# A hybrid decoder layer on eight cores: loads of the last stage reordered, own buffers for one inverse batch, four rows moved between two cores

### Which function is being tuned?

```python
u = rmsnorm(h, attn_pre_norm[l])
q_g, k_g, v_g, a_g, b_g, z_g, q_s, k_s, v_s = jnp.split(u @ w_in[l], split_idx, axis=-1)
y_g = gated_deltanet(q_g, k_g, v_g, a_g, b_g, z_g, gdn_conv_w[l], gdn_A_log[l], gdn_dt_bias[l], gdn_norm_w[l])
y_s = stick_breaking(q_s, k_s, v_s, sb_norm_w[l])
mix = jnp.concatenate([y_g, y_s], axis=-1) @ w_out[l]
h = h + rmsnorm(mix, attn_post_norm[l])
f = conv_glu_ffn(rmsnorm(h, ffn_pre_norm[l]), w_ffn_up[l], ffn_conv_w[l], ffn_conv_b[l], w_ffn_down[l])
h = h + rmsnorm(f, ffn_post_norm[l])
```

```python
A = jnp.where(strict, jnp.einsum("bhnid,bhnjd->bhnij", kb, kc) * decay, 0.0)
T = lax.linalg.triangular_solve(eye + A, eye, left_side=True, lower=True, unit_diagonal=True)
v_new = u_n - w_n @ S;  o = qd_n @ S + qk_n @ v_new;  S = S * gl_n + kd_n^T @ v_new
```

### What was edited?

Three things. The own rows of arms f and d become 490 and 330 (486 and 334 before); the sum of rows ahead of arm c stays. In arm a's first stage the last batch of inverses uses `w_row` and `front_k` in place of `blk` and `inv`, its load no longer waits for the store of the batch before, and the list scheduler gets other assumed durations and other priorities. In arm a's last stage all eight row units are loaded before x and the tables, the tables are split into three that come before the first up units and three after them (awaited by a semaphore of their own), and ScalarE and VectorE convert the first four up units after the squares and the residual sum.

```diff
 ARMS = [
-    Arm("f", [486], False, [(0, 4)], [(0, 4)], [(0, 4)]),
+    Arm("f", [490], False, [(0, 4)], [(0, 4)], [(0, 4)]),
...
-    Arm("d", [334], False, [(0, 2), (2, 4), (4, 7), (7, 10)], [(0, 3), (3, 7), (7, 10)], [(7, 10), (4, 7), (2, 4), (0, 2)]),
+    Arm("d", [330], False, [(0, 2), (2, 4), (4, 7), (7, 10)], [(0, 3), (3, 7), (7, 10)], [(7, 10), (4, 7), (2, 4), (0, 2)]),
...
+SPLIT_ARMS = ("a",)
...
+    LATE = len(BATCHES) - 1 if arm.tag in SPLIT_ARMS else None
...
+        if SPLIT:
+            TAKES.update({
...
+            "a": {"PE": "SP A3 T5 X2 F1 V T2 T1 FO OT KS T3 O A1 T4 P QN2",
+                  "DVE": "D P V KS XS F1 SP X2 OT SIL A2 CV WS1 FO A3 WS H SILQ CVQ A1 TO U QN2",
+                  "ACT": "X1 T1 SIL T5 T2 F1 P WS1 T3 WS FO X2 XS A2 T4 A3 O SILQ",
+                  "POOL": "ZF C2 A2 TR O CW XS X1 FO ZO SE ZC TRO QN2 F1 QN1 WS",
+                  "SP": "MS WL1 LB LX SI FL SO C2 XL C SPILL WL LC ST"}}
...
-            add(("LB", i), ("MS", c1 - 1), ("SI", i - 1) if i else ("X2", min(4, NT - 1), 1))
+            add(("LB", i), ("MS", c1 - 1), ("XS", NT - 1) if i == LATE else ("SI", i - 1) if i else ("X2", min(4, NT - 1), 1))
...
+        def blk_of(i):
+            return w_row if i == LATE else blk
+
+        def inv_of(i):
+            return flat_front if i == LATE else inv
...
-                    if i:
+                    if i == LATE:
+                        sp.wait_ge(front_ps, NC)
+                        sp.wait_ge(u_ok, NT - BLOCKS[0][1])
+                    elif i:
                         sp.wait_ge(inv_out[i - 1], 32)
...
-        consts = [(ident, ident_d), (post_row, post_v.partition_broadcast(P)), (pre_row, pre_v.partition_broadcast(P)),
-                  (conv_w, conv_w_d), (conv_b, conv_b_d), (ffn_row, ffn_v.partition_broadcast(P))]
-        N_CONST = 16 * len(consts)
+        consts = [(post_row, post_v.partition_broadcast(P)), (pre_row, pre_v.partition_broadcast(P)), (ident, ident_d)]
+        late_consts = [(conv_w, conv_w_d), (conv_b, conv_b_d), (ffn_row, ffn_v.partition_broadcast(P))]
+        N_CONST, N_LATE = 16 * len(consts), 16 * len(late_consts)
...
-            for n in range(2, RAW):
+            for n in range(2, KT):
                 load_w(n)
             sp.dma_start(x[:], h0[MAX_ROWS - W:].rearrange("(r p) d -> p r d", p=P)).then_inc(x_in, 16)
             for tile, dram in consts:
                 sp.dma_start(tile[:], dram).then_inc(const_in, 16)
-            for n in range(RAW, NU):
+            for n in range(KT, KT + 4):
+                load_w(n)
+            for tile, dram in late_consts:
+                sp.dma_start(tile[:], dram).then_inc(late_in, 16)
+            for n in range(KT + 4, NU):
                 load_w(n)
...
-            for n in range(2, KT + 4):
+            for n in range(2, KT):
                 hi(n)
             act.wait_ge(row_ok, KT)
             for r in range(R):
                 own_squares(0, r)
                 squares(0, acc[r][:].rearrange("p a b -> p (a b)"), r)
+            for n in range(KT, KT + 4):
+                hi(n)
...
-            for n in range(2, KT + 4):
+            for n in range(2, KT):
                 lo(n)
             dve.wait_ge(const_in, N_CONST)
...
+            for n in range(KT, KT + 4):
+                lo(n)
             for r in range(R):
                 for e in range(2):
                     dve.wait_ge(uh_ok, 2 * r + e + 1)
```

More of the change, by code:

```diff
@@ L181, in schedule @@
     def schedule():
-        COLS = [0.40 + 0.0020 * (COLUMNS - j) * (j + 1) for j in range(COLUMNS)]
+        SPLIT = arm.tag in SPLIT_ARMS
+        COL_AT, COL_PER = (0.47, 0.0024) if SPLIT else (0.40, 0.0020)
+        LAP = 0.12 if SPLIT else 0.1
+        COLS = [COL_AT + COL_PER * (COLUMNS - j) * (j + 1) for j in range(COLUMNS)]
         TAKES = {
@@ L207, in schedule @@
             "P": [("ACT", 1.3)], "Q": [("ACT", 1.1)]}
-        RANK = {
[5 rows of a table removed]
+        if SPLIT:
+            TAKES.update({
+                "CW": [("POOL", 0.4)], "C2": [("SP", 5.0), ("DMA", 2.0), ("LAG", 2.0), ("POOL", 1.2)],
+                "WS": [("ACT", 1.0), ("DVE", 1.4)], "X1": [("ACT", 1.2), ("POOL", 1.0)],
+                "XS": [("ACT", 1.1), ("POOL", 2.4)], "X2": [("PE", 0.6), ("ACT", 0.5), ("DVE", 0.75)],
+                "H": [("DVE", 0.3)], "CV": [("DVE", 2.3)], "CVQ": [("DVE", 1.4)], "SIL": [("ACT", 0.6), ("DVE", 0.6)],
+                "A1": [("PE", 0.7), ("DVE", 0.55)], "A2": [("ACT", 2.0), ("DVE", 0.6), ("POOL", 2.2)],
+                "A3": [("PE", 0.7), ("DVE", 0.8), ("ACT", 1.0)], "TR": [("POOL", 0.85)],
+                "F1": [("PE", 1.2), ("ACT", 0.4), ("DVE", 1.4), ("POOL", 4.0)],
[6 rows of a table added]
+                "QN1": [("POOL", 2.0)], "QN2": [("PE", 0.8), ("DVE", 0.5), ("POOL", 1.3)], "TRO": [("POOL", 0.85)],
+                "ZO": [("POOL", 0.5)], "ZF": [("POOL", 0.6)], "P": [("ACT", 0.95)], "Q": [("ACT", 0.8)]})
+        RANKS = {
[10 rows of a table added]
+        RANK = RANKS.get(arm.tag, RANKS[None])
         RANK = {engine: {kind: n for n, kind in enumerate(kinds.split())} for engine, kinds in RANK.items()}
@@ L218, in share_time @@
             per = 2 if what[0] == "P" and what[2] == AB else 3
-            return KT * per / SHARES * max(0.11, 0.00046 * w)
+            return KT * per / SHARES * max(0.11, (0.00048 if SPLIT else 0.00046) * w)
         def takes(what):
@@ L230, in takes @@
             if kind == "FO":
-                return ([("PE", 0.8), ("ACT", 0.5)], [("PE", 0.8), ("ACT", 0.9), ("POOL", 1.0)], [("PE", 0.4), ("DVE", 1.0)])[what[2]]
+                if not SPLIT:
+                    return ([("PE", 0.8), ("ACT", 0.5)], [("PE", 0.8), ("ACT", 0.9), ("POOL", 1.0)], [("PE", 0.4), ("DVE", 1.0)])[what[2]]
+                return ([("PE", 1.3), ("ACT", 0.5)], [("PE", 1.3), ("ACT", 0.9), ("POOL", 1.6)], [("PE", 1.0), ("DVE", 1.0)])[what[2]]
             if kind == "U":
@@ L368, in schedule, with rank_of @@
                   "T1": ("t", 1), "T4": ("t", 1), "T5": ("t", 1)}
+        def rank_of(what):
+            if what[0] == "Q":
+                return "P"
+            if SPLIT and what[0] in ("WS", "WL") and what[1] < NL:
+                return what[0] + "1"
+            return what[0]
         lines = {}
@@ L372, in schedule @@
                 if engine not in ("DMA", "LAG"):
-                    lines.setdefault((engine, "P" if what[0] == "Q" else what[0], k), []).append(what)
+                    lines.setdefault((engine, rank_of(what), k), []).append(what)
         heads_ = {line: 0 for line in lines}
@@ L447, in schedule @@
                             used, within = used + 1, within + 1
-                    part_over[what, k] = end + 0.1
+                    part_over[what, k] = end + LAP
                     while k + 1 < len(parts) and parts[k + 1][0] in ("DMA", "LAG"):
@@ L457, in schedule @@
                     if k + 1 == len(parts):
-                        over[what] = end + 0.1
+                        over[what] = end + LAP
                     break
@@ L517, in project_and_delta @@
         blk, inv, outer = m_.sb("blk", [P, S * S]), m_.sb("inv", [P, S * S]), m_.sb("outer", [P, S * S // 4])
-        inv_t = blk
+        flat_front = front_k[:].rearrange("p s h k -> p (s h k)")
+        def blk_of(i):
+            return w_row if i == LATE else blk
+        def inv_of(i):
+            return flat_front if i == LATE else inv
         half_cum, half_later = m_.sb("half_cum", [P, P]), m_.sb("half_later", [P, P])
@@ L764, in _ @@
                         sp.wait_ge(tr_ok, 8)
-                    sp.dma_start(inv[0:n], eye_d.partition_broadcast(n)).then_inc(blk_in[i], 16)
+                    sp.dma_start(inv_of(i)[0:n], eye_d.partition_broadcast(n)).then_inc(blk_in[i], 16)
                     for s in range(2):
                         sp.wait_ge(m_out[s], 64 * ((last - s) // 2 + 1))
-                    sp.dma_start(blk[0:n], rows_of(i, m_d)).then_inc(blk_in[i], 16)
+                    sp.dma_start(blk_of(i)[0:n], rows_of(i, m_d)).then_inc(blk_in[i], 16)
                 elif kind == "SI":
@@ L771, in _ @@
                     sp.wait_ge(inv_ok[i], 1)
-                    for dram, tile in ((t_d, inv), (tt_d, inv_t)):
+                    for dram, tile in ((t_d, inv_of(i)), (tt_d, blk_of(i))):
                         sp.dma_start(rows_of(i, dram), tile[0:blocks_in(i)]).then_inc(inv_out[i], 16)
@@ L1171, in substitute @@
                 below, cols = S - 1 - j, j + 1
-                m = blk[0:n].rearrange("p (j i) -> p j i", i=S)
-                t = inv[0:n].rearrange("p (i c) -> p i c", c=S)
+                m = blk_of(i)[0:n].rearrange("p (j i) -> p j i", i=S)
+                t = inv_of(i)[0:n].rearrange("p (i c) -> p i c", c=S)
                 part = outer[0:n, 0:below * cols].rearrange("p (i c) -> p i c", c=cols)
@@ L1338, in _ @@
                         dve.wait_ge(inv_step[i], 2 * COLUMNS)
```

(9 more changed lines are left out.)

### Where does the old version spend its time?

How to read it: one execution, slowest core, us unless ns; L and a number is a source line. 1 busy time by engine, 2 the same in 40 slices (tenths; PEclk the granted TensorE clock), 3 DMA queues, 4 the chain that set the end, 5 groups by cost and what they waited for, 6 DMA issues and landing times. The chain is left out here.

```text
span 969.7 us, 15913 instructions; the slowest of 8 cores (876.9 to 969.7 us)
## 1 busy us (share of the span) xinstructions
PE 820.2 (85%) x5770; PEld 699.4 (72%) x5770; DVE 591.9 (61%) x1047; ACT 439.7 (45%) x964; POOL 367.6 (38%) x438
## 2 busy tenths in 40 slices
PE   1839999989898999779995999999999934688883
PEld 1839888878897888668763888898888823566662
DVE  2565799979888696886342343332414434699992
ACT  2655645557535552533542332121212244577772
POOL 3353535454425552442221031211202200388994
PEclk9959999999899985975997999999999977799997
DMA  5633656556244622531312340404110039678860
GB/s 150 198 99 107 160 153 161 158 141 163 71 120 113 162 70 72 139 95 37 93 52 67 94 129 2 130 1 131 32 62 1 1 92 304 207 276 288 282 239 25
DMA packets 116344, 118.26 MB, mean 122 GB/s; under 512 B 35660, under 2 KB 99148, under 8 KB 116248
## 3 DMA queue, kind: packets, MB, share of 16 engines
q1 hardware_dynamic: 116248, 117.06, 40.8%
HBM read 93.32 MB, written 23.72 MB: 121 GB/s over the span
## 5 line engine op out<-in xcount | busy, mean ns | idle before, releaser
L1452 PE MATMUL ag_ring<-ax_u,ag_kept 128*128 128x388 f32 (+7 forms) x816 | 145.7, 337 | 3.0 <-DVEq L1228 2.3
L1452 PEld LDWEIGHTS ag_ring<-ax_u,ag_kept 128*128 128x128 f32 (+1 forms) x816 | 127.4, 204 | 13.7 <-issue 5.4
L1452 PE MATMUL ag_ring<-ax_u,ag_left 128*128 128x388 f32 (+2 forms) x720 | 128.3, 335 | 3.0 <-ACT ag_stage L970 2.6
L1452 PEld LDWEIGHTS ag_ring<-ax_u,ag_left 128*128 128x128 f32 x720 | 119.2, 196 | 5.9 <-ACT ag_stage L970 3.1
L1191 DVE SCALAR_TENSOR_TENSOR ag_out<-ag_stage,ag_conv_w,ag_out 128x384 f32<-128x384 f32 (+2 forms) x144 | 101.7, 707 | 15.6 <-ACT ag_stage L970 11.5
L1894 POOL TENSOR_TENSOR as_a_row<-as_a_row,as_c_row 128x768 f32<-128x768 f32 (+1 forms) x24 | 35.8, 1492 | 163.1 <-DVE as_c_row L1989 163.1
L2075 PE MATMUL as_acc<-ax_u,as_w_hi 128*128 128x384 f32 (+1 forms) x384 | 94.2, 331 | 0.0
L2075 PE MATMUL as_acc<-as_w_hi,ax_u 128*128 128x512 f32 x272 | 88.7, 401 | 2.8 <-DVE as_w_lo L1969 2.8
L896 POOL TENSOR_TENSOR ag_state_e<-ag_state,ag_e_last 128x512 f32<-128x512 f32 (+1 forms) x33 | 36.7, 1113 | 105.6 <-DVE ag_state L1362 105.6
L2075 PEld LDWEIGHTS as_acc<-ax_u,as_w_hi 128*128 128x128 f32 x384 | 67.1, 189 | 2.8 <-issue 1.9
L1976 DVE TENSOR_TENSOR as_k_lo<-as_acc,as_k_hi 128x384 fp32r<-128x384 f32 (+1 forms) x24 | 12.4, 516 | 86.0 <-ACT as_k_hi L1926 86.0
(11 more groups left out here) (281 smaller groups left out, 1795.9 us busy)
## 6 DMA issues: line engine op xcount, KB each, us to landing
af_w_more<-w_units SPq DMA_DIRECT2D x40, 512.0 KB, 5.2
ax_raw<-w_rows SPq DMA_DIRECT2D x22, 512.0 KB, 5.4
au_d<-ax_u SPq DMA_DIRECT2D x20, 512.0 KB, 4.9
ax_u<-au_d SPq DMA_DIRECT2D x6, 1536.0 KB, 12.8
ag_region<-aproj SPq DMA_DIRECT2D x32, 256.0 KB, 4.2
ax_raw<-h SPq DMA_DIRECT2D x13, 512.0 KB, 5.2
aproj<-ag_out SPq DMA_DIRECT2D x32, 192.0 KB, 2.2
ax_raw<-w_in SPq DMA_DIRECT2D x12, 512.0 KB, 4.0
```

The source lines that it names most:

```text
L1452: last = nc.tensor.matmul(to, weights(tile, wt)[:, k, 0:m], u[:, p, b % 2, k, cols], start=(j == 0), stop=(j == len(parts) - 1))
```

### How long did it take before?

| | |
|---|---|
| median of 3 executions | 978.31 us (973.37 to 1053.49) |
| the profiled execution | 971.39 us, span of its slowest core (7) 969.7 us |
| spans of cores 0 to 7 | 876.9, 967.5, 958.4, 962.1, 893.9, 894.6, 964.1, 969.7 us |
| core 7, busy share | PE 85%, PEld 72%, DVE 61%, ACT 45%, POOL 38% |
| core 7, last stage begins | at about 790 us |
| core 7, DMA | 118.26 MB, mean 122 GB/s |

### Faster or slower?

The kernel now needs 0.87% less time.

The kernel takes 965.14 us (median of 9 executions) against 973.37 us for the kernel before (9 executions); the ratio is 0.9913, 95% interval 0.9884 to 0.9941. That is a small gain, clear of the noise. The profiled execution took 964.89 us.

The account below looks back on a forecast made before the run. The core that ends last bounds the kernel: 126-row cores fall from 969.7 to 961 us (-7, -2), core 1 to 964.5 (-3) and sets the end, 5 us under 969.7; about 975 less 5 gives 970 us, range 962 to 980.

Parts of the forecast that it names:

- Several cores are close, and core 1 sets the end afterwards at about 5 us less: Core ends: core 7 at 969.7 us, core 1 967.5, core 2 958.4; afterwards core 1 ends last, 5 us under 969.7.
- The last stage of the 126-row cores opens behind loads; putting the last row weights ahead of x and the tables brings the squares 10 us forward, of which 7 us stay: Last stage of the 126-row cores: squares some 10 us earlier, about 7 us kept, 969.7 to 963 us.
- Own buffers and new priorities give -2 us, with an error of 8: First stage's last inverse batch, 126-row cores: at most the 4.23 us wait and landing go; -2 us, error 8, giving 961.
- Four of 336 columns are worth 2.6 to 3 us on core 1: Core 1's last stage of some 250 us: 1.2% of it, 2.6 to 3 us, goes; 967.5 to 964.5 us.
- The strongest way to the other side, a first stage 15 us longer, 980 us: 126-row cores: new priorities delay the first stage by 15 us, these cores end at 978, the kernel takes 980 us.
- 970 us, range 962 to 980: Whole kernel's time; chances: faster by over 2% 0.02, within 2% 0.94, slower by over 2% 0.04.
- 5 us from about 975: Whole kernel, last step: 5 us gain taken off about 975, as unprofiled executions lie at 973 to 978 us.

### Why was the prediction right, and which of its terms were off?

The main cause of the gain of 0.9% is that two sets of cores which ended at nearly the same time were both shortened. In the kernel before, the 334-row core (core 1) ended at 968.7 us and the last of the three 126-row cores at 970.9 us in the mean of 41 executions, and either could be last. With only the four rows moved, the time stayed (ratio 1.0003); with only the 126-row cores' last stage reordered, it moved by 0.2% (0.9983, not clear of noise); with both together and nothing else, it fell as with the whole change (0.9886 and 0.9886 on the same chip). The two parts alone ran on another chip than the two together, so the ratios cannot be set against one another to the last tenth of a per cent. An estimate for the chip of the parts, from core 1's spans with only the rows moved and the 126-row cores' spans with only their last stage changed, gives 966.7 us for the slowest core against 971.6 before: both together are worth about 0.5% there, where each alone gave nothing that is clear of noise. With all changes of the 126-row cores but the rows of before, the time on that chip fell by 0.5% (0.9950, interval 0.9913 to 0.9987), and core 1 was then last in 7 of 11 executions. On the chip of the pair it was 1.1%, as the 126-row cores of the kernel before ended 4 us later there.

- *Several cores are close, and core 1 sets the end afterwards at about 5 us less.* Right in kind. With the whole change core 1 was the last core in 10 of 12 executions; in the profiled one it was core 7, by 1 us, and in one it was core 2, whose arm is unchanged.
- *The last stage of the 126-row cores opens behind loads; putting the last row weights ahead of x and the tables brings the squares 10 us forward, of which 7 us stay.* Right in mechanism and size. The squares came 11 us earlier within the stage. The first up matmul, counted from the stage's first load, came 6.4 us earlier in the pair of profiles before and after and 7.1 us in the mean of all profiles (39.9 to 32.8 us). With only that stage changed, the last 126-row core ended at 962.8 us in the mean, before at 969.9 on the same chip; over all chips the stage is worth 8.2 us (971.1 to 962.9). How much comes from the loads and how much from doing the squares first was not tried. The gain keeps because the loop behind the opening is bound by VectorE at 11.2 us per step in both kernels (it was busy for 19.72 of 20 us in each), so it only starts earlier.
- *Own buffers and new priorities give -2 us, with an error of 8.* Within its error, but not shown to be there: with the new first stage alone the last 126-row core ended at 970.3 us, before at 969.9 on the same chip, and the ratio was 0.9982 (0.9941 to 1.0022). The traces of core 7 show why so little came of it. The last batch's load was indeed issued earlier, at 382.7 instead of 398.8 us. But with the new priorities VectorE finished the batch before later, its store going out at 404.5 us instead of 394.6, and it started the last batch at 406.6 us, where it had started it at 406.5 before. The last batch's result was stored at 456.1 us against 462.8 in the pair of profiles before and after; over the other profiles it was 462.9, 459.2 and 457.4 us with the new stage and 456.0, 453.0 and 458.0 with the old: no gain. What the own buffers give with the old priorities was not tried. TensorE was busy for 99 of the 110 us from 400 us on before the change as well, which speaks for a stage bound by TensorE; that is argued from the trace, not tried.
- *Four of 336 columns are worth 2.6 to 3 us on core 1.* About right. On the chip where only the rows were moved core 1 ended 2.3 us earlier (968.5 to 966.2 us), on the chip where rows and last stage were changed together 4.4 us (969.2 to 964.8). Over all executions on all chips it ended at 968.6 us with 334 rows (72 executions, standard error 0.4) and at 964.6 with 330 (29 executions, 0.6): 4.0 us.
- *The strongest way to the other side, a first stage 15 us longer, 980 us.* It did not come; the last stages of the 126-row cores began at 784.5 us in the mean with the old first stage (cores 3, 6 and 7 in four profiles) and at 786.4 with the new (the same cores in four others), 1.9 us later, which is well inside their scatter.
- *970 us, range 962 to 980.* The measured 965.1 us lies inside, 4.9 us under the point. The step that was mis-sized is the last one, "5 us from about 975": the fall was 8.2 us in the medians, 3.2 more, and the kernel before took 973.4 us, 1.6 less than the base taken. The 5 us were built from one profiled execution, 969.7 us for core 7 before and an estimated 964.5 for core 1 after. The mean of the slowest core is higher than the mean of either set, since in each execution the later one counts: 972.8 us in the 41 executions of before, where the sets' means were 968.7 and 970.9. With the whole change (12 executions) the 126-row cores lie at 958.5 us in the mean and core 1 at 963.3, and the slowest is at 963.8, close to core 1's own mean. So the kernel gained the 2 to 5 us of core 1 and in addition most of the executions in which a 126-row core had been late, up to 982 us. Not all of them: in one further execution of the whole change core 7 ended at 975.2 us, at a mean clock of 0.872.

### What carries over to other kernels?

Where several cores or arms end within one per cent of each other, a change to one of them is invisible in the time and its worth has to be read from that core's span over many executions; only the changes that shorten every member of the leading set show. At the opening of a stage that waits for loads, order the loads by first use, and convert first what the next wait needs: here the gain survived because the loop behind is bound by an engine and not by the loads. A double buffer for a batch is worth nothing while the engine that works on it is still busy with the batch before, as it was here with the new priorities.

### What did the runs show of the hardware?

The same program on the same core varied by more than the terms in question. With the old first two stages, the last stage of core 7 began at 790.0, 784.1, 780.9 and 785.6 us in four profiles. How late a core ends went along with its mean granted clock. Over ten executions of the kernel before, cores 6 and 7 were at clocks of 0.893 and 0.895 in the mean and ended at 972.1 and 971.2 us; in 31 executions on another chip they were at 0.900 and 0.903 in the mean and ended at 968.0 and 965.7 us. On core 1 an execution with a mean clock lower by 0.01 took 3 to 7 us longer, depending on the kernel (a straight line through the executions of each).

Windows of cores 6 and 7 of the kernel after, and of core 7 of the kernel before as the last line, 905 to 925 us (us, then busy time of PE, PEld, DVE, ACT, POOL; granted clock, DMA share, GB/s):

```profile
905.00:925.00 20.00, 18.93 (x75) 15.57 (x76) 18.30 (x28) 14.59 (x30) 18.57 (x14) 0.81 0.80 263
...
905.00:925.00 20.00, 19.05 (x77) 15.57 (x76) 19.72 (x26) 14.91 (x27) 17.80 (x11) 0.81 0.91 283
...
905.00:925.00 20.00, 15.84 (x71) 12.07 (x70) 19.72 (x26) 14.66 (x25) 17.80 (x12) 1.00 0.79 282
```

The change is not shown to be the cause: in the other seven profiles, five of them with parts of the change or all of it in these cores' program, the two cores had 0.91 or 1.00 there. In this stretch the up matmuls of core 7, of 512 columns, took 432 ns in the median instead of 389, 11% longer at a clock 19% lower. The loop's step took about 11.2 us at either clock, as VectorE sets it. The Trainium skill, page "TensorE: Matmul & The Clock Gate", Part 1, names a peak-current limiter that puts a whole die at 13/16 of the clock, 0.8125. The level in this trace agrees with it.
